# Expert weights in a mixture-of-experts stage: eight neighbouring rows per partition, and loads of two pieces

**Profiler page.** The page is one execution under the profiler, slowest core; times in us unless marked ns, Lnnn a source line. Parts: engine busy times, 40 slices in busy tenths (PEclk is TensorE's granted clock), DMA queues, the critical chain, the costliest instruction groups (busy, mean ns, idle before and its releaser), DMA issues.

```text
span 1218.9 us, 21799 instructions
## 1 busy us (share of the span) xinstructions
PE 1168.8 (96%) x9463; PEld 588.4 (48%) x9464; DVE 338.7 (28%) x729; ACT 212.7 (17%) x399; POOL 34.8 (3%) x65
## 2 busy tenths in 40 slices
PE   7999999999999999899899999899999889999987
PEld 4878777778765534233233433333343233334323
DVE  3666566666372302101002011010201101020112
ACT  2454333333263100000010010101010010101001
POOL 2130000000200000000000000000000000000000
PEclk9999999999999999899899999999999999999998
DMA  9614645247535899999999999999999999999993
GB/s 339 243 69 163 230 160 187 90 138 257 219 122 241 362 425 404 422 426 426 425 426 425 412 422 427 424 425 427 424 427 425 425 426 427 425 424 411 427 424 164
DMA packets 56042, 413.40 MB, mean 339 GB/s; under 512 B 4702, under 2 KB 10076, under 8 KB 32140
## 3 DMA queue, kind: packets, MB, share of 16 engines
q1 hardware_dynamic: 54464, 410.40, 82.1%
q0 software_dynamic: 944, 1.29, 0.3%
q10 hardware_dynamic: 540, 0.29, 0.1%
HBM read 410.91 MB, written 1.05 MB: 338 GB/s over the span
## 4 chain that ended last, share of the span: by engine, by line
PE 82%; DMA 9%; DVE 4%; issue 2%; ACT 2%; ACTq 0%; POOL 0%; DVEq 0%; POOLq 0%; SPq 0%
PE ps L1579 35%; PE ps L1554 6%; PE ps L1620 6%; DMA ring<-in_moe_w_gate 5%; DMA ring<-in_moe_w_down 4%; PE ps L1266 4%; PE ps L1262 4%; PE ps L1263 4%; PE ps L1558 3%; PE ps L1595 3%; PE ps L1438 2%; PE ps L1545 2%; PE ps L1389 2%; PE ps L1125 2%; ACT w_hi L918 1%
## 5 line engine op out<-in xcount | busy, mean ns | idle before, releaser
L1579 PE MATMUL ps<-ring,arena 128*32 128x448 f32 x4736 | 461.4, 548 | 12.1 <-issue 7.5
L1579 PEld LDWEIGHTS ps<-ring,arena 128*32 128x32 f32 x4736 | 155.5, 111 | 310.5 <-issue 306.5
L1620 PE MATMUL ps<-ring,arena 128*64 128x512 f32 x280 | 125.5, 602 | 14.7 <-DMA ring<-in_moe_w_down 10.7
L1621 PE MATMUL ps<-ring,arena 128*64 128x512 f32 x280 | 125.5, 602 | 0.0
L2122 DVE TENSOR_TENSOR arena<-arena,ps 128x448 f32<-128x448 f32 x38 | 22.3, 603 | 285.5 <-PE ps L1579 285.2
L1554 PE MATMUL ps<-ring,arena 128*32 128x512 f32 x504 | 87.0, 593 | 2.4 <-DVE arena L2127 2.4
L1868 DVE TENSOR_TENSOR w_lo<-ring,w_hi 128x2048 fp32r<-128x2048 f32 x31 | 71.1, 2292 | 57.1 <-ACT w_hi L918 55.1
L1555 PE MATMUL ps<-ring,arena 128*32 128x512 f32 x168 | 85.9, 593 | 0.0
L1620 PEld LDWEIGHTS ps<-ring,arena 128*64 128x64 f32 x280 | 37.3, 138 | 96.0 <-issue 71.4
L918 ACT CAST w_hi<-ring 128x2048 fp32r<-128x2048 f32 x31 | 59.1, 1909 | 112.6 <-PE ps L1266 112.6
L2104 DVE TENSOR_TENSOR h<-h,ps 128x512 f32<-128x512 f32 x32 | 22.0, 688 | 174.2 <-PE ps L1595 174.2
(11 more groups left out here) (317 smaller groups left out, 1196.9 us busy)
## 6 DMA issues: line engine op xcount, KB each, us to landing
ring<-in_moe_w_gate SPq DMA_DIRECT2D x63, 1792.0 KB, 18.9
ring<-in_moe_w_up SPq DMA_DIRECT2D x61, 1792.0 KB, 18.3
ring<-in_moe_w_down SPq DMA_DIRECT2D x56, 1792.0 KB, 21.2
ring<-in_moe_w_down SPq DMA_DIRECT2D x16, 896.0 KB, 21.3
ring<-in_ffn_w_gate SPq DMA_DIRECT2D x5, 2048.0 KB, 7.8
ring<-in_ffn_w_up SPq DMA_DIRECT2D x5, 2048.0 KB, 7.8
ring<-in_ffn_w_down SPq DMA_DIRECT2D x5, 2048.0 KB, 8.1
ring<-in_mla_w_o SPq DMA_DIRECT2D x2, 2048.0 KB, 25.1
```

The source lines that it names most:

```text
L1579: mm = pe.matmul(ps[Q * q:Q * q + Q, bank_of(a, j), 0:CH], lhs, w[:, c0:c0 + CH], start=first, stop=last)
L1620: pe.matmul(ps[0:NARROW, DOWN_BANK, :], lhs, w[:, 0:512], start=first, stop=last)
L1621: mm = pe.matmul(ps[64:64 + NARROW, DOWN_BANK + 1, :], lhs, w[:, 512:1024], start=first, stop=last)
```

**Starting point.**

| | us |
|---|---|
| median of 3 runs | 1219.54 (1219.30 to 1220.47) |
| the profiled execution | 1220.87, span 1218.9 |
| TensorE busy | 1168.8 (96%) |
| VectorE busy | 338.7 (28%) |
| ScalarE busy | 212.7 (17%) |
| the DMA queue of the weights, its packets' share of 16 engines | 82.1%, 410.40 MB |
| mean granted TensorE clock | 0.987 |

**Reference program.**

```python
def moe(xn, w_router, w_gate, w_up, w_down):        # D_MODEL 1024, D_FF_EXPERT 3584, 8 experts
    logits = (xn @ w_router).astype(jnp.float32)
    top_val, top_idx = lax.top_k(logits, TOP_K)
    ...
    hg = jnp.einsum('sd,edf->sef', xs, w_gate)
    hu = jnp.einsum('sd,edf->sef', xs, w_up)
    hh = jax.nn.silu(hg) * hu * gs[..., None]
    return jnp.einsum('sef,efd->sd', hh, w_down)
```

**Patch.** Partition p now takes rows 8p to 8p + 7 of the gate and up matrices, and piece k is the k-th of them. The activations follow: the copy that prepares the rows for the gather reorders the columns, and the gain vector is loaded once more in that order (`gff`). From the second expert on, pieces 0 to 21 of an expert are loaded in pairs, 3584 KB in runs of 28672 bytes per partition; a pair is issued when both its places are free, and TensorE waits for the whole pair. Pieces 22 and 23 stay single, piece 23 in its two halves.

```diff
+        gff = sb("gff", [P, KD])
...
+        def in_pair(m, first):
+            return not first and m < NP - 2
+
+        def pair(m):
+            return whole[:, place(m, False):place(m, False) + 2 * PIECE]
...
-            else:
+            elif m == NP - 1:
+                eng.wait_ge(s.last_landed, i * 16 + 16)
+            elif not in_pair(m, first) or m % 2 == 0:
                 eng.wait_ge(landing(m, first), i * (16 * NP // LAPS) + 16 * (turn_of(m, first) // LAPS + 1))
...
-        eg = e_gate[0].rearrange("e (k p) f -> p e k f", p=P)
-        eu = e_up[0].rearrange("e (k p) f -> p e k f", p=P)
+        eg = e_gate[0].rearrange("e (p k) f -> p e (k f)", p=P)
+        eu = e_up[0].rearrange("e (p k) f -> p e (k f)", p=P)
...
-            def piece_of_expert(m, expert):
+            def piece_of_expert(m, expert, n=1):
                 kind, half, part = pieces[m]
+                cols = slice(part * PIECE, (part + n) * PIECE)
                 if kind == "d":
-                    return ed[:, expert, half, part * PIECE:(part + 1) * PIECE]
-                return (eg if kind == "g" else eu)[:, expert, part, :]
+                    return ed[:, expert, half, cols]
+                return (eg if kind == "g" else eu)[:, expert, cols]
...
+                    if in_pair(m, first):
+                        if m % 2 == 0:
+                            room_for(i, m + 1, first)
+                            sp.dma_start(pair(m), piece_of_expert(m, expert, 2)).then_inc(landing(m, first), 16)
+                        continue
                     room_for(i, m, first)
...
+                (gff[:], g_ffn[1].rearrange("(p k) -> p k", p=P)),
...
-                act.copy(xn[:, t, :], h[:, t, :]).then_inc(s.xn_ready, 1)
+                act.copy(xn[:, t, :].rearrange("q (k p) -> q k p", k=KD), h[:, t, :].rearrange("q (p k) -> q k p", k=KD)).then_inc(s.xn_ready, 1)
...
-                    ins = act.activation(xgT[:, 4 + j, :], ps[:, GATHER_BANK + 1, j * SLOTS:(j + 1) * SLOTS], ACT.Copy, scale=gcol(V_GF1, 4 + j))
+                    ins = act.activation(xgT[:, 4 + j, :], ps[:, GATHER_BANK + 1, j * SLOTS:(j + 1) * SLOTS], ACT.Copy, scale=gff[:, 4 + j:5 + j])
...
-                                  vecT[:, V_GF1:V_GF1 + 4].unsqueeze(2).to_broadcast([P, 4, SLOTS]), ALU.mult).then_inc(s.xgT_ready_v, 1)
+                                  gff[:, 0:4].unsqueeze(2).to_broadcast([P, 4, SLOTS]), ALU.mult).then_inc(s.xgT_ready_v, 1)
```

More of the change, by code:

```diff
@@ L258, in __init__ @@
         self.ahead_loaded_c = sem("ahead_loaded_c")
+        self.last_landed = sem("last_landed")
         self.tail_landed = sem("tail_landed")
@@ L721, in load_item @@
                         src, mid = piece_of_expert(m, expert), PIECE // 2
-                        sp.dma_start(piece(m, first)[:, 0:mid], src[:, 0:mid]).then_inc(landing(m, first), 16)
+                        sp.dma_start(piece(m, first)[:, 0:mid], src[:, 0:mid]).then_inc(s.last_landed, 16)
                         sp.dma_start(piece(m, first)[:, mid:PIECE], src[:, mid:PIECE]).then_inc(s.tail_landed, 16)
@@ L1041, in _ @@
             for j in range(4):
-                ins = act.activation(xgT[:, j, :], ps[:, GATHER_BANK, j * SLOTS:(j + 1) * SLOTS], ACT.Copy, scale=gcol(V_GF1, j))
+                ins = act.activation(xgT[:, j, :], ps[:, GATHER_BANK, j * SLOTS:(j + 1) * SLOTS], ACT.Copy, scale=gff[:, j:j + 1])
             ins.then_inc(s.xgT_ready_v, 1)
@@ L1359, in _ @@
             pe.wait_ge(s.consts_loaded, 16)
-            pe.wait_ge(s.biasrows_loaded, 16 * 12)
+            pe.wait_ge(s.biasrows_loaded, 16 * 13)
             w = w_of("kvw")
@@ L1835, in _ @@
                     mla_out(i - 3)
-            dve.wait_ge(s.biasrows_loaded, 16 * 12)
+            dve.wait_ge(s.biasrows_loaded, 16 * 13)
             dve.memset(wr[:, KD:2 * KD - 1, :], 0.0).then_inc(s.y_last, 1)
```

**Forecast.** The prediction took the transfer engines, by their load rate, to bound the kernel from slice 15 on. Its sum was 1219.5 - 5 (fewer requests) + 1.5 (deeper dips) = 1216 us, with a range of 1208 to 1226 us.

**Effect.** Change in run time: +0.48%.

The changed kernel takes 1225.36 us (median of 4 runs, 1223.28 to 1226.70) against 1219.42 us for the kernel before (1217.56 to 1220.47). The ratio is 1.0048, with a 95% interval of 1.0036 to 1.0059: slower by about 5.9 us. The execution that was profiled took 1223.28 us, the fastest of the four, with a span of 1221.2 us.

A forecast was written before the change was run, and what follows sets the result against it.

The forecast's parts named there:

- The end follows the rate of the loads: From slice 15 to the end, about 760 us (427 to 1186), the load rate, 425 GB/s, sets when the kernel ends.
- Fewer, longer runs win some 5 us: Half the requests for 22 of 24 pieces of seven experts: at most 10 us to win, half of it taken.
- A coarser ring deepens the three dips by perhaps 0.5 us each: At the ends of wide items, where the rate already dips to 411 and 408 GB/s: 1.5 us lost in the sum.
- The first piece comes later, but narrow items catch up: First piece of a pair reaches TensorE about 4.3 us later; narrow items use a piece in 3 us: nothing booked.
- The reordered copy and the gain load cost nothing: Before the gather: the copy, 1 us per tile, ends 4 us earlier, and the added gain load is early: no cost.
- The way to the other side: Memory already limits the rate; loads starve 2 to 3 us after each of three wide items: about 1227 us; slower 0.30.

**Why the prediction was wrong.**

The prediction forecast 1216 us, faster, and the kernel became slower by 5.9 us (1225.36 against 1219.42 us). The time still lies within the stated range of 1208 to 1226 us, at its edge, but the direction was wrong. The main cause: loading two pieces as one makes the ring of eight places coarser at both ends, which costs 10.0 us, while the longer runs, in half as many loads, give back 3.9 us. The cost was shown with single loads that were issued two at a time and waited for two at a time: 1229.2 us against 1219.2. (An item below is the work of one expert; a wide one has more than 64 rows and keeps TensorE longer.)

- "The end follows the rate of the loads" held as far as the two go together. Kernels whose mean rate over 756 us was 423 or 424 GB/s took 1219 to 1220 us, the one at 422 took 1223, and those at 419 and 420 took 1224 to 1229 us. But the rate is in part a result: when TensorE only waited longer for single loads that were issued as before, the rate fell too (422 GB/s). TensorE limits the kernel as well. In the kernel before, the chain of waits holds no load from 583.07 us, the start of the first wide item, to 757.7 us; nearly all of it there is TensorE's work. That item takes 120.8 us up to the next item's first gate matmul (703.86 us), while the 44.04 MB of one expert take 103.6 us at 425 GB/s; the narrow item behind it takes 85.3 us and waits for loads again.
- "Fewer, longer runs win some 5 us" held in sign and nearly in size, the size by luck: it was half of an upper bound, and nothing spoke for the half. (The DMA shares in the rows that it read are 0.99 to 1.01, not 1.00 to 1.02, which changes nothing in the sum.) From 724 to 864 us the loads ran at 429 to 430 GB/s with pairs and at 426 with single pieces, whatever else was changed; by the medians the longer runs bring 3.9 us.
- "A coarser ring deepens the three dips by perhaps 0.5 us each" is the term that failed by its size: 1.5 us were booked. Demanding room for two pieces, with nothing else coarser, took 1223.9 us, a cost of 4.8 us. The forecast read the shallow dips at the ends of the wide items (411 and 408 GB/s) as a small loss that would stay small. They were the sign that the queue was short there (loads landed 10 to 11 us after their issue, against a median of 19.3): with pairs 12.9 us lie between two issues where one load lasts 8.6 us, and for 4 us the rate falls to 280, 330 and 205 GB/s behind the three wide items. A further hole, 227 GB/s at 464 to 472 us in the down stage of the first item, was not foreseen; the kernel before had 348 GB/s there.
- "The first piece comes later, but narrow items catch up" was booked at nothing, and that step failed too. Waiting for two pieces alone took 1223.1 us, a cost of 4.0 us; the third wide item started at 1003.8 us instead of 998.8. So a narrow item did not catch up by its end: the wide item behind it started later, on work that then keeps TensorE busy. That it also frees its places later fits the lower rate (422 GB/s against 424), but was not tested by itself.
- "The reordered copy and the gain load cost nothing" held. The copy went from 1.05 to 2.06 us per tile, and with the row order alone the kernel took 1219.28 us against 1219.06.
- The way to the other side that the prediction named, loads starved at the ends of the wide items, ending at about 1227 us (outside its own range), is what happened, but only as about half of the cause; slower had 0.30. That its time came near is partly luck: it left out the wait for two pieces and also the gain of the longer runs, and these nearly cancel (4.0 and 3.9 us).

Where the holes arise was shown too. With the third gate pair alone loaded singly the hole moved to the fourth pair (266 GB/s at 704 to 708 us) and no gain could be told (1224.0 us). With all four gate pairs single it vanished, and the kernel took 1220.2 us against 1219.2. So nearly all of the loss belongs to the gate pairs, which wait on places that a down stage frees slowly; their room and their arrival were not undone apart. Why the remaining pairs, at 430 GB/s between the items, still bring no gain over the kernel before is open. Its trace gives a hint: TensorE no longer waits for gate loads (4.3 us before), but longer for down loads (14.8 us against 10.7). With every piece single in the new row order the waits were 1.2 and 13.8 us, so this is not shown.

The Trainium skill, page "DMA: Bandwidth & Descriptors", section "Bandwidth", gives a ceiling of about 435 GB/s for the ports through which the transfers go, and 425 for a transfer of 16 MB. The traces agree: the rates here, 426 GB/s with single pieces and 429 to 430 with pairs, lie between the two figures and leave little for longer runs to win.

**What to carry to other kernels.**

Here a stream that already ran at 426 GB/s gained one per cent at most from longer runs, and paid for it in the granularity of the ring: count both ends, room that must be free before an issue, and data that must land before the first use. Compare the longest gap between two issues with what is still queued at that moment, and take a shallow dip in the rate as a queue about to run dry rather than as a cost of its own size. If larger loads are wanted, keep small ones at least where the consumer frees places slowly: that took nearly all of the loss away, though larger loads elsewhere brought no gain here.

**What the runs showed of the hardware.**

Runs of 28672 bytes in loads of 3584 KB, instead of 14336 bytes in loads of 1792 KB, lifted the undisturbed rate from 426 GB/s to between 429 and 430, over the window from 724 to 864 us, in all three kernels with pairs against all five with single pieces, the kernel before among them. Whether the length of the runs or the smaller number of loads does it was not separated. The order of the rows in memory, neighbouring or 128 apart per piece, made no difference (424 and 423 GB/s over 756 us). Reading with a stride of eight values doubled the copy on ScalarE, from 1046 to 2062 ns for 128x1024 values.
